# Issuing a decoder layer's first 13 transfers from two engines instead of one

**Profile.** The page is one execution under the profiler, slowest core; times in us unless marked ns, Lnnn a source line. Parts: engine busy times, 40 slices in busy tenths (PEclk is TensorE's granted clock), DMA queues, the critical chain, the costliest instruction groups (busy, mean ns, idle before and its releaser), DMA issues.

```text
span 377.9 us, 6903 instructions; the slowest of 8 cores (377.1 to 377.9 us)
## 1 busy us (share of the span) xinstructions
PE 371.4 (98%) x2991; PEld 339.2 (90%) x2991; DVE 143.4 (38%) x330; ACT 94.1 (25%) x205; POOL 18.5 (5%) x35
## 2 busy tenths in 40 slices
PE   8999999999999999999999999999999999999995
PEld 6757788899987778999988999999999999999994
DVE  1398503289756575732223432125221220000102
ACT  2356464244434333443211100240000000101101
POOL 2000000037100000000001000000000000000000
PEclk9999999999999999999999999999999999999998
DMA  7999265849950002993897789999999999991001
GB/s 168 300 291 341 74 176 160 223 125 238 282 138 0 2 1 58 276 279 114 222 308 249 214 238 277 334 343 336 305 273 288 284 287 276 288 266 38 2 0 71
DMA packets 14994, 76.94 MB, mean 204 GB/s; under 512 B 2756, under 2 KB 3668, under 8 KB 7284
## 3 DMA queue, kind: packets, MB, share of 16 engines
q1 hardware_dynamic: 14820, 76.24, 68.6%
q10 hardware_dynamic: 144, 0.26, 0.2%
HBM read 74.51 MB, written 2.23 MB: 203 GB/s over the span
## 4 chain that ended last, share of the span: by engine, by line
PE 93%; DMA 3%; SPq 1%; DVE 1%; ACT 0%; issue 0%; DVEq 0%
PE pair L716 56%; PE pri L756 10%; PE pri L647 7%; PE pair L730 4%; PE pri L773 3%; DMA xt_raw<-x_prior_t_first 3%; PE pri L740 2%; PE aux L602 2%; PE pair L647 1%; PE aux L659 1%; PE aux L878 1%; PE aux L856 1%; DVE wk_lo L1401 1%; DVE xt_raw L1383 0%; PE aux L982 0%; PE aux L966 0%
## 5 line engine op out<-in xcount | busy, mean ns | idle before, releaser
L716 PE MATMUL pair<-xn,slot_a 128*128 128x136 f32 x640 | 77.3, 280 | 0.0
L716 PEld LDWEIGHTS pair<-xn,slot_a 128*128 128x128 f32 x640 | 75.2, 190 | 1.8 <-issue 1.7
L1196 ACT ACTIVATE sq<-x 128x272 f32<-128x272 f32 x3 | 1.3, 430 | 94.0 <-DVE x L1497 94.0
L716 PE MATMUL pair<-xn,slot_e 128*128 128x136 f32 x192 | 23.3, 280 | 0.0
L716 PE MATMUL pair<-xn,slot_d 128*128 128x136 f32 x192 | 23.1, 280 | 0.0
L716 PEld LDWEIGHTS pair<-xn,slot_d 128*128 128x128 f32 x192 | 22.5, 190 | 0.2 <-issue 0.2
L716 PEld LDWEIGHTS pair<-xn,slot_e 128*128 128x128 f32 x192 | 22.7, 190 | 0.0
L756 PE MATMUL pri<-kw_hi,xd_hi 128*128 128x512 f32 x56 | 22.7, 405 | 0.0
L756 PE MATMUL pri<-kw_lo,xd_hi 128*128 128x512 f32 x56 | 21.9, 390 | 0.0
L756 PE MATMUL pri<-kw_hi,xd_lo 128*128 128x512 f32 x56 | 21.8, 390 | 0.0
L1492 DVE SCALAR_TENSOR_TENSOR hx<-pair,ms_row 128x272 f32<-128x272 f32 x14 | 6.2, 442 | 35.4 <-PE pair L716 35.3
(11 more groups left out here) (383 smaller groups left out, 599.9 us busy)
## 6 DMA issues: line engine op xcount, KB each, us to landing
slot_a<-blocks SPq DMA_DIRECT2D x31, 1024.0 KB, 7.2
slot_d<-blocks SPq DMA_DIRECT2D x10, 1024.0 KB, 10.0
slot_e<-blocks SPq DMA_DIRECT2D x8, 1024.0 KB, 8.6
slot_c<-blocks SPq DMA_DIRECT2D x5, 1024.0 KB, 9.3
xnat<-x_prior SPq DMA_DIRECT2D x7, 512.0 KB, 13.5
slot_k<-blocks SPq DMA_DIRECT2D x3, 1024.0 KB, 7.8
slot_n<-blocks SPq DMA_DIRECT2D x3, 1024.0 KB, 7.7
xt_raw<-x_prior_t SPq DMA_DIRECT2D x5, 512.0 KB, 11.4
```

Source lines behind the costliest of these rows:

```text
L716: last = mm(pair[e % 2][:, u, 0:TO], w[:, at:at + P], x[:, k0 + k, :], start=(first and k == 0), stop=(final and k == KT - 1))
```

**Timings so far.**

| what | value |
|---|---|
| device time, 3 runs | 379.70, 380.14 and 403.33 us, median 380.14 |
| profiled execution: first to last instruction of the slowest core | 377.9 us (cores 377.1 to 377.9) |
| TensorE busy | 371.4 us, 98% of the span |
| VectorE, ScalarE busy | 143.4 us, 94.1 us |
| DMA, over the span | 76.94 MB, mean 204 GB/s |
| granted TensorE clock, both dies | 0.997 |
| filler products (16 records) | 0.98 to 6.14 us; the first own key product starts at 6.18 |
| sizes in each of pieces 0 and 1 | own x 136 KB, key blocks 256 KB each, first prior's x 128 KB |
| sizes in piece 2 | own x 272 KB, key blocks 512 KB each, first prior's x 256 KB |
| constants first; each other prior's x | 16 KB; 512 KB |

**Computes.**

```python
def trunk_layer(x, ...):
    xn = rmsnorm(x, norm_attn)
    proj = xn @ w_in
    mq, mk, mv, mo, mi, mf, aq, ak, av, ga, gb = jnp.split(proj, ...)
    ...
    h, C, n, m = mlstm_chunked(hq, hk, hv, i_log, logf, C0, n0, m0)
    ...
    branch_a = jax.nn.sigmoid(mo) * h
    branch_b, kc, vc = swa_prompt(qa, ka, va, sk)   # swa_sample with a cache
    merged = jax.nn.sigmoid(ga) * branch_a + jax.nn.sigmoid(gb) * branch_b
    x = x + merged @ w_out
    xn2 = rmsnorm(x, norm_mlp)
    x = x + jnp.square(jax.nn.relu(xn2 @ w_up)) @ w_down
    return x, C, n, m, kc, vc
```

**Modification.** ScalarE issues seven of the first 13 transfers ahead of its first wait: own x of each piece and one key block of each (1, 0, 1), and the first prior's x of piece 1. SyncE issues six: the constants, the other key block of each piece (0, 1, 0), and the first prior's x of pieces 0 and 2. SyncE then goes on with the other priors at once. Sizes, destinations, semaphores and all other work are as before.

```diff
+        def load_own(queue, n):
+            queue.dma_start(x2[:, PIECE_K[n], :], xo_d[n]).then_inc(own_in[n], 16)
+
+        def load_first_keys(queue, n, blk):
+            at = slice(PIECE_K[n].start * WC, PIECE_K[n].stop * WC)
+            queue.dma_start(wk_raw[:, blk, at], wk_d[n][blk]).then_inc(wk_in[blk][n], 16)
+
+        def load_first_prior(queue, n):
+            queue.dma_start(xt_raw[:, 0, PIECE_K[n], :], xp0_d[n]).then_inc((part_x_in + xp_in[0:1])[n], 16)
...
         @block.sync
...
             sp_q.dma_start(cst[:, 0:N_FIRST], cst_d[:, 0:N_FIRST]).then_inc(first_in, 16)
-            for n, ks in enumerate(PIECE_K):
-                at = slice(ks.start * WC, ks.stop * WC)
-                sp_q.dma_start(x2[:, ks, :], xo_d[n]).then_inc(own_in[n], 16)
-                sp_q.dma_start(wk_raw[:, 0, at], wk_d[n][0]).then_inc(wk_in[0][n], 16)
-                sp_q.dma_start(wk_raw[:, 1, at], wk_d[n][1]).then_inc(wk_in[1][n], 16)
-                sp_q.dma_start(xt_raw[:, 0, ks, :], xp0_d[n]).then_inc((part_x_in + xp_in[0:1])[n], 16)
+            load_first_keys(sp_q, 0, 0)
+            load_first_prior(sp_q, 0)
+            load_first_keys(sp_q, 1, 1)
+            load_first_keys(sp_q, 2, 0)
+            load_first_prior(sp_q, 2)
             load_prior(1)
             load_prior(2)
...
         @block.scalar
...
+            load_own(act, 0)
+            load_first_keys(act, 0, 1)
+            load_own(act, 1)
+            load_first_keys(act, 1, 0)
+            load_first_prior(act, 1)
+            load_own(act, 2)
+            load_first_keys(act, 2, 1)
             act.wait_ge(first_in, 16)
```

**Outcome.** New time over old: 1.0053, so slower.

| | before | with the change |
|---|---|---|
| median of the undisturbed runs | 379.43 us | 381.30 us |
| all 20 runs, median | 391.17 us | 381.31 us |

The ratio is 1.0053, 95% interval 1.0038 to 1.0068: the change makes the kernel 0.53% slower, 2.0 us of 379.4 (1.4 to 2.6 us). The two medians differ by 1.9 us; one run of 384.51 us with the change lifts the ratio a little. Disturbed runs are left out of it on both sides; they alone raise the median of all runs before to 391.17 us.

The account below looks back on a forecast made before the run. The prediction took the early transfers to be bound by DMA bandwidth, not issue. A loss of 1.2 to 2.0 us, less some of 0.86 us idle, gave net about 0.8 us on 380.1: 380.9 us, range 379.2 to 382.6 us.

Parts of the forecast that it names:

- the mechanism and its two parts: In the first 22 us, SyncE's priors compete with ScalarE's last transfers, and the last own x slips, holding back own keys.
- bandwidth bounds the stretch, not issue: From 6 to 14.5 us the DMA engines are 97% busy, so transfers are limited by bandwidth; issues last about 0.43 us each.
- an earlier first transfer frees nothing: At the start, 16 fixed filler records end at 6.14 us and the first key product starts at 6.18, so nothing is won.
- the size of the last block's delay, 1.2 to 2.0 us: Second key block of the last piece: 1.9 to 2.7 us later in the stream, less 0.7 us for the sooner start.
- the idle time as a cushion: Part of TensorE's idle time in the first 22.2 us was taken off the loss, leaving net about 0.8 us.
- some of the 0.86 us: TensorE's gaps of 0.39 us before 7.74, 0.24 before 14.48 and 0.23 before 22.20, partly subtracted from the loss.
- about then: The last piece's second key block landed near 16.34 us, and TensorE was said to need it at about that time.

**Why the forecast had the direction and not the size.**

**The main cause.** The change made the kernel slower, 1.0053 of the time before, because ScalarE's last two transfers land about 2.4 us later: the last piece's own x (VectorE takes it from 14.36 us instead of 11.83, median of the cores) and the last piece's second key block (ScalarE rounds it from 17.69 instead of 15.32). They are not issued later: on core 5 ScalarE issues the block at 5.18 us, where SyncE had issued it at 6.07. TensorE works through the key products in order. On four of the eight cores it waits 0.20 to 0.44 us for own x, and on six it waits 0.21 to 1.08 us for the second block; the first prior's keys end at 23.33 us instead of 21.56, and behind that TensorE has no idle time up to 40 us in which to make it good. With only these two transfers put back on SyncE, in the old order and ahead of the other priors' x, the time was 1.0002 of before. With one engine issuing everything, but in the order that two queues in turn would give, it was 1.0039. So it is the order, and not the second issuer.

**Right: the mechanism and its two parts.** The forecast said that the other priors, which SyncE now issues next, would compete with ScalarE's last ones, and that own x would slip as well. With the other priors held back until 9.8 to 11.7 us, by core, the time fell to 1.0017: about two thirds of the loss come from priors that pass (a third to all of it by the intervals), and own x stayed late, at 14.13 us. How the rest divides between the order among the 13 and the held priors stays open. The Trainium skill's page "DMA: Bandwidth & Descriptors", section "Queues, rings and completion order", says that each DMA engine takes turns between the queues that have work, packet by packet. The trace agrees from 8.25 to 12 us: the queues of SyncE (q1) and ScalarE (q10) on core 5 moved almost the same number of packets, as the profile counts them, but SyncE's were about twice as large:

```profile
q1 hardware_dynamic: 263, 0.74, 62.4%
q10 hardware_dynamic: 271, 0.38, 35.4%
```

The columns are packets, MB and the share of the 16 engines. On the other cores it is 257 to 292 packets against 265 to 291. From 12 to 16 us the counts are near each other on some cores only (215 against 200 on core 5, 315 against 170 on core 1). The landing times fit the same order: 512 KB took 13.4 us on ScalarE's queue and 10.2 us on SyncE's, and the one-queue kernel, ordered as if two queues took turns, rounds its last block at 17.95 us against 17.69.

**Right: bandwidth bounds the stretch, not issue.** On core 5, between 6 and 14.5 us the DMA engines moved 299 GB/s at 97% busy with two issuers, 294 GB/s at 97% with one; from 14.5 to 22.2 us 290 against 287. The Trainium skill's page "DMA: Bandwidth & Descriptors", section "Issuing engines are not separate DMA queues", says that a second issuer saves only the time of issuing; the trace agrees.

**Right: an earlier first transfer frees nothing.** Own x of the first piece was taken 1.41 us sooner (3.42 against 4.83), and the first own key product started at 7.01 us against 6.99.

**Wrong: the size of the last block's delay, 1.2 to 2.0 us.** This is the step that made the forecast too small. It put the block 0.6 to 0.8 MB further back in the stream, 1.9 to 2.7 us, and took off 0.7 us for the sooner start of the stream. The block was rounded 2.37 us later, and both terms were off. When it was rounded, the DMA engines had moved 4.31 MB instead of 3.47 (median of the cores, bytes from the start of the span to that moment). That is 0.84 MB or, at 287 GB/s, 2.9 us, above both ends of the forecast. Its low end took equal shares by bytes, and of the 4.31 MB SyncE's queue had moved 2.58 and ScalarE's 1.74; its high end, by packets, came near. The lead was there, but smaller: at 16 us the changed kernel had moved 3.83 MB against 3.68, 0.5 us of the stream. On core 5 the numbers are 4.46 MB instead of 3.78, and a lead of 3.71 MB against 3.67, so that next to nothing came off there.

**Wrong: the idle time as a cushion.** The forecast then brought 1.2 to 2.0 us down to a net 0.8 us by taking "some of the 0.86 us" of TensorE's gaps off. A gap ahead of the wait can't absorb it; of the three only the 0.23 us before the next prior's products at 22.20 lay behind it. These were also gaps of core 5: on four of the eight cores the profile names no wait of TensorE up to 23 us. The larger cushion was another, where the forecast said that TensorE needed the block "about then". On core 5 that was so within 0.2 us. In the median of the cores the block was rounded at 15.32 us before, but TensorE came to it only near 16.2 (half of a run of 3.9 us from 14.23). So the delay shrank on its way:

| later than before, us | median of 8 cores | core 5 |
|---|---|---|
| last key block rounded | 2.37 | 2.27 |
| first prior's keys end | 1.77 | 2.28 |
| first product with the keys' low part starts | 1.46 | 1.77 |

Some 0.9 us were absorbed in the median and 0.5 on core 5. The amount that was taken off, about 0.8 us, is thus near the median by luck, because most of it did not come from those gaps, and it is 0.3 too much for core 5. The timed runs put the loss at 2.0 us (1.4 to 2.6), above the 1.46 of the median and near the 1.77 of the slowest core. The 0.8 us of the forecast lies below all of these, because the delay itself was put at 1.6 us in the middle and measured 2.37. The range of 379.2 to 382.6 us held the median of 381.31, by its width and not by these terms.

**What to carry to other kernels.**

When the transfers at a start are bound by bandwidth, a second issuing engine does not bring them sooner, it reorders them: whatever stands last on the second queue now competes with everything that the first engine issues next. Keep the transfers that are needed last on one queue in the order of need, and give the second engine only transfers that are needed early. Here two or five of the thirteen on ScalarE cost nothing (0.9989 and 1.0002), and seven, with the last block among them, cost 0.53%. Count the shares of the queues by packets and their sizes, and not by equal bytes. In the sum of such a forecast two things count against a new wait: how long the transfer had lain ready before it was needed, and the idle time behind it. The idle time ahead of the wait does not.

**What the runs showed that was not expected.**

- **Issues grow longer from the tenth or eleventh transfer on, with one issuer or two.** An issue usually takes 0.41 to 0.45 us. In the changed kernel both engines stick at their sixth, the eleventh and twelfth in all: 2.08 and 2.07 us on core 5, and between 0.50 and 2.08 us over the eight cores. Before, with one issuer, the first that took longer than 0.44 us was the tenth, eleventh or twelfth, by core; on core 5 it was the eleventh, at 5.41 us, with 0.62 us. Part of the lead in issuing goes there. What limits it was not tried.
- **The early DMA rate sags with it.** The view of the DMA of the changed kernel on core 5, first 30 us in slices of 0.75 us, stands below; the busy share of the slices from 3.75 to 5.25 us is 4 tenths, at 49 and 130 GB/s. Before, the sag was one slice, 3.0 to 3.75 us at 4 GB/s. By 5.25 us the changed kernel had moved 0.52 MB and the one before 0.45 MB (each slice's rate times 0.75 us): a lead of 0.07 MB, or 0.2 us of the stream. In the median of the cores it was larger, 0.62 MB against 0.44.

```profile
DMA  0039944998999999998999899999899997999999
GB/s 0 0 45 272 194 49 130 287 225 264 305 320 279 270 286 330 345 359 291 339 273 310 288 253 279 368 240 273 257 333 344 311 392 233 314 348 283 333 322 350
```
